# Weight sharing between two token streams cut from three stages to one, with fewer early sample states, one read of the input and an unscaled residual

**Profiler page.** The page is one execution under the profiler, slowest core; times in us unless marked ns, Lnnn a source line. Parts: engine busy times, 40 slices in busy tenths (PEclk is TensorE's granted clock), DMA queues, the critical chain, the costliest instruction groups (busy, mean ns, idle before and its releaser), DMA issues.

```text
span 3154.9 us, 47576 instructions; the slowest of 8 cores (3141.6 to 3154.9 us)
## 1 busy us (share of the span) xinstructions
PE 2906.1 (92%) x16106; PEld 1371.3 (43%) x16416; DVE 1499.5 (48%) x2556; ACT 1099.8 (35%) x1682; POOL 399.4 (13%) x521
## 2 busy tenths in 40 slices
PE   5998899889999988799999999989999999988897
PEld 2444444434444433344444444434444444434453
DVE  0226455673352356556334435563533336665633
ACT  0213433352241254453323333342322125456432
POOL 2001211100010032130000010100000002223200
PEclk8999999989999999899999999999999999989999
DMA  9876366658999887688988633324344443423351
GB/s 193 194 175 141 99 155 170 158 140 215 228 224 202 228 196 200 137 205 235 279 269 248 230 128 107 127 101 135 127 135 144 137 141 113 155 97 124 107 180 65
DMA packets 173193, 523.86 MB, mean 166 GB/s; under 512 B 19744, under 2 KB 24736, under 8 KB 172704
## 3 DMA queue, kind: packets, MB, share of 16 engines
q1 hardware_dynamic: 106112, 353.80, 32.9%
q0 software_dynamic: 32032, 99.89, 20.4%
q10 hardware_dynamic: 34816, 67.12, 6.8%
HBM read 480.42 MB, written 140.20 MB: 197 GB/s over the span
## 4 chain that ended last, share of the span: by engine, by line
PE 73%; DMA 9%; DVE 7%; issue 6%; ACT 4%; POOL 1%; SPq 0%; DVEq 0%; another core or an unknown queue 0%; ACTq 0%; POOLq 0%
PE ps L796 72%; DMA wbf<-s_wb 6%; DVE s_xa L1407 3%; DMA s_xb<-xT 1%; ACT s_reg L1163 1%; ACT L1163 1%; ACT s_regC L1163 1%; DVE s_reg L1410 1%; DVE s_reg L1671 1%; PE ps L800 1%; ACT s_xb L1163 1%; DMA s_wb<-wbf 1%; DVE s_reg L1407 0%; DVE s_fp L1407 0%; DMA s_wb<-wts 0%
## 5 line engine op out<-in xcount | busy, mean ns | idle before, releaser
L796 PE MATMUL ps<-s_xb,s_wb 128*128 128x512 bf16 x7118 | 1644.8, 385 | 116.8 <-DMA s_xb<-xT 25.0
L796 PEld LDWEIGHTS ps<-s_xb,s_wb 128*128 128x128 bf16 x7296 | 712.2, 99 | 979.0 <-issue 175.5
L796 PE MATMUL ps<-s_reg,s_wb 128*128 128x512 bf16 x3779 | 869.2, 384 | 47.7 <-ACT s_reg L1163 12.1
L1407 DVE TENSOR_TENSOR s_reg<-ps,s_reg 128x512 bf16<-128x512 f32 x352 | 242.8, 691 | 1003.5 <-PE ps L796 800.3
L1163 ACT ACTIVATE s_reg<-ps 128x512 bf16<-128x512 f32 x520 | 304.3, 596 | 951.0 <-PE ps L796 938.7
L796 PEld LDWEIGHTS ps<-s_reg,s_wb 128*128 128x128 bf16 x3856 | 375.2, 99 | 500.7 <-issue 74.1
L1163 ACT ACTIVATE s_xb<-s_xa 128x512 bf16<-128x512 f32 x192 | 120.7, 629 | 548.4 <-DVE s_xa L1410 450.4
L1739 POOL DMA_DIRECT2D s_wb<-wts x185 | 100.1, 544 | 1143.0 <-PE ps L796 845.4
L1163 ACT ACT_TABLE_LOAD x131 | 168.1, 1283 | 82.9 <-PE ps L796 71.9
L1410 DVE SCALAR_TENSOR_TENSOR s_xa<-ps,s_xa 128x512 f32<-128x512 f32 x128 | 88.1, 688 | 222.3 <-PE ps L796 222.2
L1163 ACT ACTIVATE s_xb<-s_xa,s_ptab 128x512 bf16<-128x512 f32 x160 | 118.8, 805 | 89.0 <-DVE s_xa L1407 88.8
(11 more groups left out here) (108 smaller groups left out, 1600.8 us busy)
## 6 DMA issues: line engine op xcount, KB each, us to landing
s_wb<-wbf SPq DMA_DIRECT2D x433, 512.0 KB, 3.8
s_wb<-wts POOLq DMA_DIRECT2D x177, 512.0 KB, 8.9
wbf<-s_wb SPq DMA_DIRECT2D x177, 512.0 KB, 7.7
s_regC<-sret ACTq DMA_DIRECT2D x64, 512.0 KB, 6.2
ret_s<-s_regC ACTq DMA_DIRECT2D x64, 512.0 KB, 8.4
s_xa<-xT SPq DMA_DIRECT2D x16, 512.0 KB, 14.8
yT<-s_xa SPq DMA_DIRECT2D x16, 512.0 KB, 7.9
s_wb<-wbf SPq DMA_DIRECT2D x12, 416.0 KB, 3.5
```

Source lines behind the costliest of these rows:

```text
L796: return e.matmul(out, lhs, rhs, start=start, stop=stop)
L1407: return e.tensor_tensor(out=out, in0=x, in1=y, op=op)
```

**Timings so far.**

| | before |
|---|---|
| time, median of 3 | 3156.91 us (3156.6 to 3157.38) |
| profiled execution | 3156.51 us, span of the slowest core 3154.9 us |
| PE busy | 2906.1 us (92%) |
| DVE busy | 1499.5 us (48%) |
| ACT busy | 1099.8 us (35%) |
| POOL busy | 399.4 us (13%) |
| DMA moved | 523.86 MB |
| chain that ended last | PE 73%, DMA 9%, DVE 7%, issue 6%, ACT 4%, POOL 1% |

**Task.**

```python
def trunk(x, pos, ...):                       # ALPHA = 4 ** 0.25
    for layer in range(2):
        x = layer_norm(ALPHA * x + 0.5 * swiglu(x, ffn1_w_in[layer], ffn1_w_out[layer]), ln_g[layer, 0], ln_b[layer, 0])
        if layer == 0:
            m, s = retention_mixer(x, pos, ret_states[0], ret_w_in[0], ret_gn_g[0], ret_w_out[0])
        else:
            m, cb, h = rglru_mixer(x, conv_states[0], lru_states[0], ...)
        x = layer_norm(ALPHA * x + m, ln_g[layer, 1], ln_b[layer, 1])
        x = layer_norm(ALPHA * x + 0.5 * swiglu(x, ffn2_w_in[layer], ffn2_w_out[layer]), ln_g[layer, 2], ln_b[layer, 2])
    return x, ...
```

**Modification.**

- SHARED goes from 3 to 1: the streams share tiles in the first feed-forward alone.
- PAUSE goes from 40 to 24: 24 sample states come before the recurrence, 40 after it.
- Copies to the bf16 scratch are placed by `with_keeps()`, up to three tiles ahead of the first use, and not at the step that uses the tile. The lag in the shared stage is 4 for the first 12 tiles, and a new constraint ties stream 1's tile use to when the copy was asked for.
- The input of group 0 is loaded once, as float32 into `xa`, and copied to bf16 `xb` on chip (stream 0 by ScalarE and VectorE, stream 1 and the samples by GpSimd). Before, it was loaded a second time with a cast.
- The residual stays unscaled: the scaling instructions (`lk`, `xscale`) are gone, ALPHA times the LayerNorm's gain enters the addition of the stage's output, its bias enters the subtraction of the mean, the square and the sum. Feed-forward sums are kept twice as large, with four times the epsilon.

```diff
-SHARED = 3
+SHARED = 1
-PAUSE = 40
+PAUSE = 24
...
 def schedule():
-    o.units.append(("load",))
+    o.units += [("load",), ("xa", 0, 0)]
...
+                if c == 1 and steps[1][at[1]][0] == 0 and not both(1) and any(copied.get(tiles[1] + i, it) > it + i - RING - 1 for i in range(n)):
+                    ready[c] = math.inf
+                elif not both(c) or c == 0:
-                    if both(c) and tiles[0] - tiles[1] >= LAG:
+                    if both(c) and tiles[0] - tiles[1] >= (4 if tiles[0] < 12 else LAG):
                         ready[c] = math.inf
...
+            if (g, c) == (0, 0):
+                copied.update({tiles[c] + i: it + i for i in range(n)})
-        if g == 0 and c == 0 and n:
-            o.units += [("keep", it + i) for i in range(n)]
...
-            if not final:
-                for q in range(8):
-                    o.at(ln_at + 21.4 + 2.0 * q, ("lk", g, k, c, q))
...
+def with_keeps(units, uses):
+    first, fed = {}, {}
+    for i, u in enumerate(units):
+        if u[0] == "feed":
+            fed[u[1] + RING] = i
+        for n in range(TILE_USERS.get(u[0], 0)):
+            first.setdefault(u[-1] + n, i)
+    at = {}
+    low = 0
+    for it in sorted(first):
+        if uses[it][0:2] == (0, 0):
+            low = max(low, first[it] if it < RING else min(first[it], max(first[it - 3], fed[it] + 1)))
+            at.setdefault(low, []).append(("keep", it))
+    out = []
+    for i, u in enumerate(units):
+        out += at.get(i, []) + [u]
+    return out
...
 # VectorE, output of a stage
-                        if k in FFN_STAGES:
-                            i = stt(xa[c][:, oc, :], src, 0.5, xa[c][:, oc, :], MUL, ADD)
-                        else:
-                            i = tt(xa[c][:, oc, :], src, xa[c][:, oc, :], ADD)
+                        if hd > 0:
+                            i = tt(x, src, x, ADD)
+                        elif k == 0:
+                            i = stt(x, x, 2.0 * ALPHA, src, MUL, ADD)
+                        else:
+                            i = stt(x, x, PD((k - 1) * 8 + oc), src, MUL, ADD)
...
 # VectorE, LayerNorm
-                        tt(xa[c][:, kc, :], xa[c][:, kc, :], mean[:, :], SUB).then_inc(*SUB_.tick((g, k, c, kc)))
+                            i = stt(xa[c][:, kc, :], xa[c][:, kc, :], PD(48 + (k - 1) * 8 + kc), mean[:, :], ADD, SUB)
-                elif kind == "lk":
-                    ts(xa[c][:, kc, :], xa[c][:, kc, :], PD(k * 8 + kc), PD(48 + k * 8 + kc), MUL, ADD).then_inc(*XAR.tick((g, k + 1, c, kc)))
...
 # GpSimd, start
-                    load_w(0)
-                    for q in range(4):
-                        load_xb(0, 0, q)
-                    for it in range(1, 6):
+                    for it in range(RING):
                         load_w(it)
-                    for q in range(4):
-                        load_xb(0, 1, q)
-                    e.dma_start(out=xbS[:], in_=xT_d[:, :, SCOLS]).then_inc(*XBLS.tick(0))
-                    for it in range(6, RING):
-                        load_w(it)
+                    for kc in range(KC):
+                        w.wait_ge(XAL[1][kc // 2], (0, kc // 2))
+                        e.tensor_copy(out=xb[1][:, kc, :], in_=xa[1][:, kc, :]).then_inc(*INI.tick(("xb", kc)))
```

More of the change, by code:

```diff
@@ L67 @@
 CT_LAY, CT_W = _layout([("ksc", 16), ("kdec", 16), ("geps", 16), ("triS", SC), ("kscS", 4), ("kdecS", 4),
-                        ("gepsS", 4 * SC), ("rowmask", SB), ("lneps", 1), ("quarter", 1), ("one", 1)])
+                        ("gepsS", 4 * SC), ("rowmask", SB), ("lneps", 1), ("lneps4", 1), ("quarter", 1), ("one", 1)])
 PT_LAY, PT_W = _layout([("ln_g", 48), ("ln_b", 48), ("gn_g", 16), ("conv_w", 40), ("conv_b", 10),
@@ L99, in build_ctab @@
     put("lneps", LN_EPS)
+    put("lneps4", 4.0 * LN_EPS)
     put("quarter", 0.25)
@@ L330, in due @@
             if cost:
-                self.units += [x[2] for x in self.side if x[2][0].endswith("_") and x[1] < self.steps]
-                self.side = [x for x in self.side if not (x[2][0].endswith("_") and x[1] < self.steps)]
+                own = (unit[0] + "_",) + unit[1:]
+                self.units += [x[2] for x in self.side if x[2][0].endswith("_") and x[1] < self.steps and x[2] != own]
+                self.side = [x for x in self.side if not (x[2][0].endswith("_") and x[1] < self.steps and x[2] != own)]
             self.units.append(unit)
@@ L363, in schedule @@
     uses = []
+    copied = {}
     read = set()
@@ L403, in schedule @@
                 n, it = steps[c][at[c]][6], len(uses)
-                if not both(c) or c == 0:
+                if c == 1 and steps[1][at[1]][0] == 0 and not both(1) and any(copied.get(tiles[1] + i, it) > it + i - RING - 1 for i in range(n)):
+                    ready[c] = math.inf
+                elif not both(c) or c == 0:
                     if it + n - 1 >= RING - 3 and any(x not in read for x in range(max(0, it - RING), it + n + 2 - RING)):
                         ready[c] = math.inf
-                    if both(c) and tiles[0] - tiles[1] >= LAG:
+                    if both(c) and tiles[0] - tiles[1] >= (4 if tiles[0] < 12 else LAG):
                         ready[c] = math.inf
@@ L449, in schedule @@
         if kind == "up" and k == 0 and g == 0 and c == 0 and arg == 4:
-            o.units += [("consts",), ("xa", 0, 0)]
+            o.units.append(("consts",))
             o.at(end + 24.0, ("constsA",))
-        if kind == "up" and k == 0 and g == 0 and c == 1 and arg == 0:
+        if kind == "up" and k == 0 and g == 0 and c == 0 and arg == 0:
             o.units += [("xa", 0, 1), ("xaS",)]
-        if kind == "up" and k == 0 and arg == 12:
-            o.units += [("xscale", g, c)] + ([("xscaleS",)] if c == 1 and g == 0 else [])
+        if kind == "up" and k == 0 and g == 0 and c == 1 and arg == 12:
+            o.units.append(("xscaleS",))
         if kind == "out" and k == 0 and c == 0 and arg == 0:
@@ L486, in schedule @@
                 o.at(ln_at + 13.4, ("lbS", k))
-            if not final:
-                for q in range(8):
-                    o.at(ln_at + 21.4 + 2.0 * q, ("lk", g, k, c, q))
-            elif g + 1 < NG:
+            if final and g + 1 < NG:
                 o.at(ln_at + 3.4, ("xb", g + 1, c))
@@ L498, in schedule @@
         o.due()
-    return with_feeds(o.units), uses
+    return with_keeps(with_feeds(o.units), uses), uses
 TILE_USERS = {"up": 1, "out": 1, "rq": 1, "rk": 1, "rv": 2, "rg": 1, "ro": 1, "rx": 1, "rb": 1, "rt": 2}
@@ L520, in with_feeds, with sum_scale @@
     return out
+def with_keeps(units, uses):
[15 more added lines that the diff above has]
+    return out
 def done_in(n, nk):
     return [oc for oc in range(KC) if n * 16 < (oc + 1) * nk <= (n + 1) * 16]
+def sum_scale(k):
+    return 2.0 if k in FFN_STAGES else 1.0
 SCHED, USES = schedule()
@@ L612, in build_once @@
         ptab = sb("ptab", [128, PT_W], F32)
-        pder = sb("pder", [128, 96 + 10], F32)
+        pder = sb("pder", [128, 96 + 10 + 6], F32)
         pdh = sb("pdh", [128, 20], F32)
@@ L727, in build_once @@
         WS = [sig(f"m_h{i}", 16) for i in range(RING)]
-        XBL = [[sig(f"m_xb{c}_{q}", 16) for q in range(4)] for c in range(2)]
-        XAL = [sig(f"m_xa{c}", 16) for c in range(2)]
+        XBL = [sig(f"m_xb{c}", 16) for c in range(2)]
+        XAL = [[sig(f"m_xa{c}_{q}", 16) for q in range(4)] for c in range(2)]
         YST = [sig(f"m_y{c}", 16) for c in range(2)]
-        XBLS, XALS, YSTS, PTL, CTL, KTL, ROTL, RPO, RSI, RSL, RSO, CPO = (
-            sig("m_" + n, 16) for n in ("xbS", "xaS", "yS", "ptab", "ctab", "ktab", "rot", "retp", "recSin", "recSlru", "recSout", "cpout"))
+        XALS, YSTS, PTL, CTL, KTL, ROTL, RPO, RSI, RSL, RSO, CPO = (
+            sig("m_" + n, 16) for n in ("xaS", "yS", "ptab", "ctab", "ktab", "rot", "retp", "recSin", "recSlru", "recSout", "cpout"))
         UL = [sig(f"m_ul{i}", 16) for i in range(NU)]
@@ L810, in wait_x @@
                 if k == 0:
-                    w.wait_ge(XBL[c][kc // 2], (g, kc // 2 * 2 + 1))
+                    if g > 0:
+                        w.wait_ge(XBL[c], (g, 3))
+                    elif c == 1:
+                        w.wait_ge(INI, ("xb", kc))
+                    elif kc % 2 == 0:
+                        w.wait_ge(XBR, (0, 0, 0, kc))
+                    else:
+                        w.wait_ge(XAR, ("xb", kc))
                 else:
@@ L816, in wait_xS @@
                 if k == 0:
-                    w.wait_ge(XBLS, 0)
+                    w.wait_ge(INI, "xbS")
                 else:
@@ L1176, in scalar @@
             for kind, *a in SIDE_SCHED:
-                if kind == "constsA":
+                if kind == "load":
+                    for kc in range(0, KC, 2):
+                        w.wait_ge(XAL[0][kc // 2], (0, kc // 2))
+                        act(xb[0][:, kc, :], xa[0][:, kc, :], AF.Copy).then_inc(*XBR.tick((0, 0, 0, kc)))
```

(93 more changed lines are left out.)

**Outcome.** New time over old: 0.9871, so faster.

| | before | after |
|---|---|---|
| time, median | 3157.25 us | 3122.5 us |
| ratio to before, 95% interval | | 0.9871 (0.9857 to 0.9884) |
| profiled execution, span of its slowest core | 3156.51, 3154.9 us | 3115.95, 3114.4 us |
| PE busy | 2906.1 us | 2909.8 us |
| DVE busy | 1499.5 us | 1416.8 us |

Ratios here are taken over the undisturbed executions, so beside them the text gives the time of a profiled execution where a median holds disturbed ones. The kernel is 1.3% faster, about 41 us by the ratio.

The account below looks back on a forecast made before the run. TensorE was taken to bound the kernel (2906 us of matmul in 3155 us), leaving about 249 us idle to win. Terms: 3157 - 12 - 27 - 4 - 2 = 3112 us, range 3080 to 3143 us.

Parts of the forecast that it names:

- The untied streams: First retention, 300 to 700 us: untying saves 30 us of idle time and a few of clock, less some; counted 27 us.
- The price of the reloads: Untied 300 to 700 us: 65 more reloads, 34 MB, 226 GB/s in all, near the 218 that 700 to 1000 carries.
- Fewer early states: Sixteen sample states move from before the recurrence to after it, where the DMA share is lower: 2 us saved.
- The start: First 100 us: loading the input once saves some 4 MB, 20 us of traffic; 12 us expected at the span's end.
- The unscaled residual: Whole kernel: 160 scalings, 91 us of VectorE, go away; VectorE isn't the bottleneck, so 4 us at the ends of stages.

**Why the prediction was right in its total and wrong in its main step.**

The prediction was 3112 us (3080 to 3143), faster; measured were 3122.5 us, a ratio of 0.9871. The total held by luck: a part that had no price paid for one that was priced with the wrong sign.

**The main cause.** It is the earlier copies of the weight tiles to the bf16 scratch. Put into the kernel before alone, they gave a ratio of 0.9858 (0.9836 to 0.9879), 45 us; taken out of the changed kernel alone, they cost it 30 us (3149.2 us), and there the stretch from stream 0's recurrence LayerNorm to stream 1's last LayerNorm of the group went from 407.8 to 440.4 us. The prediction had no term for them. Their path: SyncE issues the copies and the reloads in one order. A copy placed at the step that uses its tile stands behind reloads that wait for a free place. The place of the copied tile isn't free until the copy has landed, so the fetch of the next float32 tile waits, and ten tiles later TensorE does. The profile before had said so. The copies hold 6% of the span on the chain that ended last (1% or less after). GpSimd waited 194.3 us for copies from 700 to 1700 us (12.8 us after), and TensorE waited for tiles from wts up to 9.4 us at a time in the recurrence. The moment of the longest wait, on SyncE's line of time in the kernel before (start, duration):

```profile
1313.28 0.32 SPq L1881 DMA_DIRECT2D s_wb<-wbf  x1
1313.69 0.86 SPq L1873 DMA_DIRECT2D wbf<-s_wb  x2
1324.88 0.32 SPq L1881 DMA_DIRECT2D s_wb<-wbf  x1
1325.31 0.37 SPq L1873 DMA_DIRECT2D wbf<-s_wb  x1
```

Copies go out only right behind a reload, though the queue stood still for some 10 us before it. On GpSimd's:

```profile
1298.71 0.54 POOL L1739 DMA_DIRECT2D s_wb<-wts  x1 [5.51 <-PE ps L796]
1312.83 0.53 POOL L1739 DMA_DIRECT2D s_wb<-wts  x1 [13.59 <-DMA wbf<-s_wb]
1324.05 1.59 POOL L1739 DMA_DIRECT2D s_wb<-wts  x3 [10.68 <-DMA wbf<-s_wb]
```

and on TensorE's, 11 us after the last of them was issued:

```profile
1335.11 1.44 PE L796 MATMUL ps<-s_xb,s_wb 128*128 128x512 bf16 x3 [9.38 <-DMA s_wb<-wts]
```

TensorE's direct waits for tiles from 1000 to 1700 us were 22.7 us before (15.6 and 7.1) and 1.9 us with the copies ahead alone. For the rest of the 45 us the traces show two things and no more: another wait became shorter (for VectorE's part of the recurrence, `s_cc`, 18.0 to 11.4 us), and the granted clock of the recurrence of stream 1 rose from 0.91 to 0.95 (the two levels are 1.2 and 2.4 GHz, so less of the stretch ran at the lower one).

**The untied streams: predicted -27 us, measured +13 us.** This step of the prediction failed: it said that streams which each take tiles of their own, and no longer share them in the retention and the feed-forward behind it, would save 27 us. It read the 53.7 us of idle time from 300 to 700 us as the price of the tie, because the second group's retention, untied, idles 23.0 us. But the two differ in more than the tie: the first also carries the sample states (184 matmuls of theirs from 300 to 700 us, and none from 1850 to 2250 us). Tied again for three stages and otherwise unchanged, the changed kernel took 3105.2 us (0.9831 against 0.9871), and 10.7 us of the difference lie between stream 1's first LayerNorm and stream 0's recurrence LayerNorm, where the streams are untied (927.3 against 938.0 us). The new wait is ScalarE's. It handles the states and TensorE's evictions (the copies of its results out of PSUM) in one order, and before it loads a state it waits for the store that frees one of three buffers. With the streams untied, the DMA share from 290 to 760 us is 0.82 where it is 0.59 with them tied, and ScalarE waits 24.1 us for states' loads and 28.5 us at issues between their loads and stores, of which the tied kernel shows nothing in that window. From 300 to 700 us the median store of a state took 13.4 us to land, and 7.2 us with the streams tied; these stores hold 4% of the span on the changed kernel's chain that ended last, and with the streams tied less than 1%. One such moment, on ScalarE in the changed kernel:

```profile
705.67 1.06 ACT L1197 ACTIVATE s_regC<-s_regC 128x1024 bf16<-128x1024 f32 x1 [8.33 <-DMA s_regC<-sret]
710.55 0.38 ACTq L1203 DMA_DIRECT2D s_regC<-sret  x1
711.02 0.57 ACTq L1208 DMA_DIRECT2D ret_s<-s_regC  x1
711.61 1.28 ACT L1197 ACT_TABLE_LOAD   x1 [4.88 <-issue]
```

and TensorE at its end:

```profile
718.77 3.57 PE L823 MATMUL ps<-s_xb,s_wb 128*128 128x512 bf16 x8 [9.87 <-ACT s_reg L1197]
```

The pace bears it out: with the early states 20 us apart and not 12, all but 3 us of these waits of ScalarE are gone, TensorE's wait for ScalarE from 290 to 760 us falls from 43.2 to 28.1 us (18.3 us with the streams tied), and the untied kernel takes 3100.4 us (0.9798). So untying may yet be worth something once the states keep out of its way; the kernel tied and at the slower pace was not tried, so it isn't shown whether a slower pace would help the tied streams too. The Trainium skill bears on both halves. In "DMA: Bandwidth & Descriptors", section "Issuing engines are not separate DMA queues", it says that transfers started by the scalar, sync or gpsimd engine run on the same 16 DMA engines and interleave. The trace agrees: ScalarE's state loads began to be waited for (0 to 24.1 us) when SyncE's reloads of weights were added. In "TensorE: Matmul & The Clock Gate", section "Architectural detail: the array is 16× 32×32, not 1× 128×128", it calls the queue of ScalarE strictly first in, first out. The moment above agrees: the eviction for which TensorE waited 9.87 us stood behind a wait for a state's load (8.33 us), one at issues (4.88 us) and the retention's own work on ScalarE.

**The price of the reloads.** The prediction set 65 more reloads, 34 MB, in 400 us (226 GB/s in all) against a stretch that carried 218 GB/s without hurt, and found it harmless for the weights. The 65 came (498 reloads in all, and 433 before), but spread over both untied stages: 32 from 300 to 700 us, where 196 GB/s moved, and 38 in place of 3 from 700 to 1000 us. For the weights it was right: in the changed kernel TensorE waited for no reload. It was wrong to ask it of the weights alone: the added traffic was paid for by the states' transfers, which the comparison left out.

**Fewer early states: predicted -2 us, measured none or -28 us.** With tied streams, 24 and not 40 is within the noise (the kernel before with the copies ahead, 0.9851 against 0.9858). With untied ones it is 28 us (the changed kernel with 40 took 3145.4 us). It isn't relief of the recurrence, as the prediction's reason (less DMA load later on) had it, but ScalarE's waits for states in the feed-forward ahead of it: 55.7 us of them for loads between 760 and 1040 us with 40 states, and none with 24.

**The start: predicted -12 us for the single read of the input, measured -2.6 us.** The term was mis-sized. The second LayerNorm comes at 290.6 and not 293.2 us, and even this can't be told from nothing: three kernels with the old start reach it at 289.1 to 293.7 us, and five with the new one at 290.4 to 292.5 us. The waits for the input (25.0 us) went, and others took their place: 12.7 us for the first weight tile, 10.5 us for ScalarE's copies of the input and 8.9 us for GpSimd's.

**The unscaled residual: predicted -4 us, measured small.** In the second group from stream 1's retention LayerNorm to the last LayerNorm nothing else of the change acts. There the kernel went from 864.1 us (2268.7 to 3132.8) to 861.8 us (2226.2 to 3088.0), but a kernel that kept the scalings (the one before with the copies ahead and 24 early states) took 861.7 us as well. VectorE lost 83 us of busy time in the whole span, and no gain from it can be told from the noise. Input, residual and first lag together made some 6 us: from 0.9851, of that same kernel, to 0.9831, of the changed kernel with the streams tied, and the intervals overlap.

In sum, by the ratios and in this order: copies ahead -45, fewer early states -2, input, residual and lag -6, untying +13, together some -40 us. In another order the parts differ, since the states' number and the tie act on each other.

**What to carry to other kernels.**

When a ring of buffers is fed by one queue and drained by two readers, look at what the feeding queue waits for: a wait for the consumer is a full ring, a wait for a copy-out is a fetch that starts late. It costs time where it reaches the consumer, which the consumer's own waits tell, and then it can be fixed by placing the copy earlier in its queue, with no less traffic. Before a stretch's idle time is put down to one of its properties, name everything else that runs in it; here the second group's retention, without the tie, was also one without sample states. And compare stretches between events that both kernels have, with the work that moved between them counted off, not between equal times.

**What the runs showed that was not expected.**

- The states' pace alone, 12 to 20 us between early states, moved the kernel by 23 us (0.9871 to 0.9798), at a DMA share from 290 to 760 us as high as in the changed kernel (0.84 against 0.82).
- The same kernel, the fastest, has GpSimd waiting 190.0 us for copies from 700 to 1700 us, as much as the slowest (194.3 us before the change). 16.4 us of it, and not 92.6, lie behind 1230 us, and TensorE waited 2.8 us for tiles from 1000 to 1700 us, and not 22.7. The total of such a wait is a hint and no measure of the loss.
- Direct waits of 22.7 us of TensorE for tiles, from 1000 to 1700 us before the change, stood for a loss of some 45 us. Part of the rest is later waits that shrank with them (18.0 to 11.4 us for `s_cc`) and clock (0.91 to 0.95 in the recurrence of stream 1); the runs don't split the rest further.
- The number of early states was worth 28 us with untied streams and nothing measurable with tied ones, so its worth can't be read from one kernel alone.
